# Index heads summed by sign matrices on TensorE, the block mask inside the contraction, three ET buffers

### What does this kernel compute?

```python
def indexer(q_b, qi, ki, wi):                    # dsa_branch, per block of 128 queries
    logits = jnp.einsum('bthd,bsd->bths', qi_b, ki) * (IDX_DIM ** -0.5)      # 4 index heads
    score = jnp.einsum('bths,bth->bts', jax.nn.relu(logits), wi_b)
    score = jnp.where(key_pos[None, None, :] <= t[None, :, None], score, NEG)
    _, idx = lax.top_k(score, 256)
    ...
    p = masked_softmax(s, mask)                  # attention over the 256 gathered keys

def selected_branch(q, ks, vs, sel_idx):         # 16 of 64 blocks of 64 keys per query and group
    ...
    mask = (kpos <= t[None, :, None, None])[:, :, :, None, :]
    s = jnp.einsum('btgrd,btgkd->btgrk', q_b, k_sel) * ATTN_SCALE
    p = masked_softmax(s, mask)

def hybrid_layer(...):
    h = rms_norm(x, norm_gain)
    proj = jnp.einsum('bsd,dc->bsc', h, w_in)
    ...                                          # q/k norms and rope on every branch
    o_nsa = g[..., 0:1] * o_cmp + g[..., 1:2] * o_sel + g[..., 2:3] * o_win
    o_nsa = o_nsa.reshape(B, S, NSA_WIDTH) * jax.nn.silu(z_n)
    o_dsa = dsa_branch(q_d, k_d, v_d, qi_r, ki_r, wi) * jax.nn.silu(z_d)
    mixed = jnp.concatenate([o_nsa, o_dsa], axis=-1)
    return x + jnp.einsum('bsc,cd->bsd', mixed, w_out)
```

### Which lines change?

The index query is multiplied by the magnitude of its head's weight before the logits, and four diagonal matrices with the weights' signs are made on GpSimd. After the relu TensorE adds the four heads by matmuls with these matrices, with the causal masks, into FF (a "sum" job per 1024 keys), and VectorE only copies the sum to SC. From tile 8 on, one relu in four of each full 1024 keys goes to VectorE, and there are four RR buffers, not two. For sel, queries and block mask lie in one 128-row operand QMT for each group, and the keys lie beside a block indicator in KT, so that one 128-deep matmul gives masked scores. ET has three buffers, not two. The key layout gets a fifth part, and the transposes of the mask and of the queries into QMT are eight, not one.

```diff
 
 TANH_FROM = 7
+
+
+
+RELU_ON_VECTOR_FROM = 8
+
+
+def index_pieces(j):
+
+    pieces = []
+    for c, w in enumerate(spans(j)):
+        for half in range((w + 511) // 512):
+            pieces += [("idx", j, 2 * c + half, pair) for pair in range(2)]
+        pieces.append(("sum", j, c, 0))
+    return pieces
+
+
+def on_vector(key):
+    kind, j, ch, pair = key
+    return kind == "idx" and j >= RELU_ON_VECTOR_FROM and ch % 2 == 1 and pair == 1
 
...
     at_ = d0
     if nxt_:
-        for k_ in range(2 * nchunks(i_ + 1)):
+        for k_, piece_ in enumerate(index_pieces(i_ + 1)):
             at_ = min(d0 + k_, last_)
-            put(at_, "idx", i_ + 1, k_ // 2, k_ % 2)
+            put(at_, *piece_)
     at_ = min(max(at_, s0 - 4), last_)
...
             continue
         JOB[key] = len(JOB)
-        if kind in ("idx", "z"):
+        if kind in ("idx", "sum", "z"):
             BEFORE[key] = [k for k in in_bank if k]
...
 
 
-PAIR = {}
 READ = {}
-n_ = 0
+SUMMED = {}
+RELUED = {}
 for key_ in JOB:
-    if key_[0] == "idx":
-        PAIR[key_[1:]] = len(PAIR)
-    if key_[0] != "out":
-        n_ += 1
-    READ[key_] = n_
+    if key_[0] == "sum":
+        SUMMED[key_] = len(SUMMED) + 1
+    elif key_[0] == "idx" and on_vector(key_):
+        RELUED[key_] = len(RELUED) + 1
+    elif key_[0] != "out":
+        READ[key_] = len(READ) + 1
 
 
 def build():
-    nc = bass.Bass("TRN2", target_bir_lowering=False)
+    nc = bass.Bass("TRN2", target_bir_lowering=False, dynamic_dma_scratch_size=1024)
 
...
         ktmp2_b = sbuf(es, "ktmp2b", [128, 8, 64])
         gcs = sbuf(es, "gcs", [128, 2, 128])
-        qr = [sbuf(es, "qr%d" % w, [128, 4, 2, 64], BF16) for w in range(2)]
+        QM = [sbuf(es, "QM%d" % k, [128, 4, 4, 64], BF16) for k in range(2)]
+        qrd = sbuf(es, "qrd", [128, 4, 2, 64], BF16)
+        signs = [sbuf(es, "signs%d" % k, [128, 4, 128], BF16) for k in range(2)]
+        wmag = sbuf(es, "wmag", [128, 2, 4])
         qirot = sbuf(es, "qirot", [128, 4, 64], BF16)
...
         with ExitStack() as es2:
             SC = sbuf(es2, "SC", [128, S_LEN])
-            e4 = sbuf(es2, "e4", [128, 16, 128], BF16)
             junk8 = sbuf(es2, "junk8", [128, S_LEN], U8)
-            RR = [junk8[:, k * 2048:(k + 1) * 2048].bitcast(BF16).rearrange("p (a b) -> p a b", b=512) for k in range(2)]
+            RR = [sbuf(es2, "RR%d" % k, [128, 2, 512], BF16)[:] for k in range(2)]
+            RR += [junk8[:, k * 2048:(k + 1) * 2048].bitcast(BF16).rearrange("p (a b) -> p a b", b=512) for k in range(2)]
             negd = sbuf(es2, "negd", [128, S_LEN], BF16)
             xr = sbuf(es2, "xr", [128, 1024])
             mixT = sbuf(es2, "mixT", [128, 8, 128], BF16)
-            nsel = sbuf(es2, "nsel", [128, 2, 64], BF16)
-            nselT = sbuf(es2, "nselT", [128, 4, 128], BF16)
+            QMT = sbuf(es2, "QMT", [128, 2, 512], BF16)
             Zs += [sbuf(es2, "Zs%d" % k, [128, 1024], BF16) for k in (1, 2)]
-            ET = [sbuf(es2, "ET%d" % k, [128, 2, 512], BF16) for k in range(2)]
+            ET = [sbuf(es2, "ET%d" % k, [128, 2, 512], BF16) for k in range(3)]
             cmpneg = sbuf(es2, "cmpneg", [128, 256], BF16)
...
                 for h in range(2):
                     rows = slice(64 * h, 64 * h + 64)
-                    m = mm(FF[:, h, 0:w], QiT[rows, pair, :], KT[rows, 3, ch * 512:ch * 512 + w], True, True)
+                    m = mm(FF[:, h, 0:w], QiT[rows, pair, :], KT[rows, 4, ch * 512:ch * 512 + w], True, True)
+                m.then_inc(p_F, 1)
+
+            def sum_job(key):
+
+                _, j, c, _ = key
+                n = nkeys(j)
+                bank_free(key)
+                for half in range((spans(j)[c] + 511) // 512):
+                    ch = 2 * c + half
+                    w = min(512, n - ch * 512)
+                    first, last = ch == 0, ch * 512 + w == n
+                    for pair in range(2):
+                        source = ("idx", j, ch, pair)
+                        if on_vector(source):
+                            e.wait_ge(v_R, RELUED[source])
+                        else:
+                            e.wait_ge(a_F, READ[source])
+                        for h in range(2):
+                            m = mm(FF[:, half, 0:w], signs[j % 2][:, 2 * pair + h, :], RR[2 * half + pair][:, h, 0:w],
+                                   pair == 0 and h == 0, pair == 1 and h == 1 and not first and not last)
+                    if first:
+                        m = mm(FF[:, half, 0:128], ident, mab[:, 0:128], False, not last)
+                    if last:
+                        m = mm(FF[:, half, w - 128:w], ident, mab[:, 128:256], False, True)
                 m.then_inc(p_F, 1)
...
                 elif kind == "nsT":
                     e.wait_ge(v_nsel, 2 * j + 2)
-                    transpose_job((kind, j, w), [nsel[:].rearrange("p g b -> p (g b)")])
+                    transpose_job((kind, j, w), [QM[j % 2][:, r, 2 * g:2 * g + 2, :].rearrange("p a d -> p (a d)")
+                                                 for g in range(2) for r in range(4)])
                 elif kind == "qT":
                     e.wait_ge(g_qr, 2 * j + w + 1)
-                    transpose_job((kind, j, w), [qr[w][:, r, :, :].rearrange("p g d -> p (g d)") for r in range(4)])
+                    both = qrd[:] if w else QM[j % 2][:, :, 1:3, :]
+                    transpose_job((kind, j, w), [both[:, r, :, :].rearrange("p g d -> p (g d)") for r in range(4)])
                 elif kind == "mxT":
                     e.wait_ge(g_mix, j + 1)
                     transpose_job((kind, j, w), [mixed[:, c * 128:(c + 1) * 128] for c in range(8)])
                 elif kind == "out":
                     e.wait_ge(a_F, READ["mxT", j, 0])
                     project_job((kind, j, w), half, mixT, wOb, 512 * w, 512, 2)
+                elif kind == "sum":
+                    sum_job((kind, j, w, half))
                 else:
...
                     e.wait_ge(v_negd, i + 1)
                     e.wait_ge(a_F, READ["qT", i, 1])
-                    keys, Q = KT[:, 2, ks], QdT[i % 2]
+                    keys, Q = KT[:, 3, ks], QdT[i % 2]
                     masks = [[(negd[:, ks], i4[:])]] * 2
                 else:
-                    e.wait_ge(d_e4, 16)
+                    e.wait_ge(d_e4, 32)
                     e.wait_ge(a_F, READ["nsT", i, 0])
-                    keys, Q = KT[:, 0, ks], QnT[i % 2]
                     for g in range(2):
-                        rows = slice(64 * g + 32 * (kt // 16), 64 * g + 32 * (kt // 16) + 32)
-                        masks[g] = [(e4[rows, kt % 16, :], nselT[rows, :, :].rearrange("p r q -> p (r q)"))]
                         if kt == 0:
...
                 for g in range(2):
                     rows = slice(64 * g, 64 * g + 64)
-                    m = mm(P[:, g, :], keys[rows, :], Q[rows, :, :].rearrange("p r q -> p (r q)"), True, not masks[g])
+                    if kind == "sel":
+                        m = mm(P[:, g, :], KT[:, g, ks], QMT[:, g, :], True, not masks[g])
+                    else:
+                        m = mm(P[:, g, :], keys[rows, :], Q[rows, :, :].rearrange("p r q -> p (r q)"), True, not masks[g])
                 for k in range(len(masks[0])):
...
                         v = Vaug[:, kt, {"sel": 0, "win": 1, "dsa": 2}[kind], g, :]
                     for r in range(4):
-                        m = mm(OO[:, g, r * width:(r + 1) * width], ET[s % 2][:, g, r * 128:(r + 1) * 128], v,
+                        m = mm(OO[:, g, r * width:(r + 1) * width], ET[s % 3][:, g, r * 128:(r + 1) * 128], v,
                                first and r == 0, last and r == 3)
...
                 e.wait_ge(p_F, JOB[key] + 1)
                 if kind == "idx":
-                    m, n = PAIR[key[1:]], min(512, nkeys(j) - w * 512)
-                    e.wait_ge(v_negd, j)
-                    if m >= 2:
-                        e.wait_ge(v_R, 2 * (m - 1))
-                    act(RR[m % 2][:, :, 0:n], FF[:, :, 0:n], AF.Relu).then_inc(a_F, 1)
+                    n = min(512, nkeys(j) - w * 512)
+                    if w % 2:
+                        e.wait_ge(v_negd, j)
+                    act(RR[2 * (w % 2) + key[3]][:, :, 0:n], FF[:, :, 0:n], AF.Relu).then_inc(a_F, 1)
                     return
...
                 for kind, j, w, half in pieces:
                     if kind == "idx":
-                        read_out_job((kind, j, w, half))
+                        if not on_vector((kind, j, w, half)):
+                            read_out_job((kind, j, w, half))
                     elif kind == "z":
                         if (w, half) == (1, 1):
                             read_out_job((kind, j, 0))
-                    elif kind != "out" and half == 1:
+                    elif kind not in ("out", "sum") and half == 1:
                         read_out_job((kind, j, w))
...
```

(97 more changed lines are left out.)

1 line of the change is left out of this document (removed).

### What did one profiled run look like?

The page is one execution under the profiler, slowest core; times in us unless marked ns, Lnnn a source line. Parts: engine busy times, 40 slices in busy tenths (PEclk is TensorE's granted clock), DMA queues, the critical chain, the costliest instruction groups (busy, mean ns, idle before and its releaser), DMA issues.

```text
span 1601.0 us, 36297 instructions; the slowest of 8 cores (1590.6 to 1601.0 us)
## 1 busy us (share of the span) xinstructions
PE 1232.4 (77%) x10974; PEld 620.5 (39%) x11124; DVE 1141.4 (71%) x1895; ACT 1120.0 (70%) x1434; POOL 724.7 (45%) x854
## 2 busy tenths in 40 slices
PE   2788886757778778687878787878878878879795
PEld 1455554423333334243434343434334343344342
DVE  2666664278767787787979797887969879779400
ACT  3777763456566767677777877778687786787774
POOL 2568755777766565381726171532505325020201
PEclk9988887877787989899999999999999899898888
DMA  7677756100100110101000001010000100000001
GB/s 215 162 176 178 178 130 159 44 18 18 45 31 15 45 32 2 45 2 45 16 30 16 30 2 45 2 45 2 16 31 1 45 1 2 30 2 2 28 1 41
DMA packets 37608, 77.08 MB, mean 48 GB/s; under 512 B 6832, under 2 KB 16048, under 8 KB 37168
## 3 DMA queue, kind: packets, MB, share of 16 engines
q1 hardware_dynamic: 37424, 74.75, 17.3%
HBM read 66.34 MB, written 8.39 MB: 47 GB/s over the span
## 4 chain that ended last, share of the span: by engine, by line
DVE 32%; PE 27%; issue 16%; ACT 15%; POOL 6%; DMA 3%; DVEq 1%; SPq 1%; ACTq 0%; POOLq 0%
DVE s_junk L1302 14%; PE p_pp L619 13%; ACT s_ET L895 8%; PE p_ff L619 8%; PE p_oo L619 5%; ACT s_junk L895 3%; DVE s_SC L1115 3%; DVE s_thr L1112 2%; DVE s_kbufa L1107 2%; DVE s_krota L1107 2%; POOL s_ktmpb L1458 2%; POOL s_ktmp2a L1437 1%; DVE s_junk L1277 1%; DVE s_ktmpa L1107 1%; DMA s_xta<-x_all 1%
## 5 line engine op out<-in xcount | busy, mean ns | idle before, releaser
L895 ACT ACTIVATE s_ET<-p_pp 128x1024 bf16<-128x1024 f32 x644 | 650.3, 1025 | 155.1 <-PE p_oo L619 151.1
L1302 DVE TENSOR_SCALAR_CACHE_REDUCE s_junk<-s_SC,s_thr 128x512 uint8<-128x512 f32 (+14 forms) x165 | 429.6, 2604 | 18.8 <-DVE s_thr L1112 1.4
L619 PEld LDWEIGHTS p_oo<-s_Vaug,s_ET 128*128 128x128 bf16 x4960 | 227.9, 101 | 176.4 <-issue 108.4
L619 PE MATMUL p_oo<-s_Vaug,s_ET 128*128 128x65 bf16 x4960 | 271.2, 200 | 8.7 <-ACT s_OcmpA L895 5.8
L1115 DVE SCALAR_TENSOR_TENSOR s_SC<-s_junk,s_wi,s_SC 128x512 f32<-128x512 bf16 (+1 forms) x213 | 165.0, 775 | 78.2 <-ACT s_junk L895 62.2
L1458 POOL TENSOR_TENSOR s_OselA<-s_OselA,s_cfB 128x512 f32<-128x512 f32 x16 | 16.7, 1043 | 417.3 <-DVE s_SC L1107 266.7
L619 PE MATMUL p_pp<-s_QnT,s_KT 64*128 64x512 bf16 x696 | 144.8, 410 | 58.2 <-ACT s_ET L895 55.4
L619 PE MATMUL p_pp<-s_QdT,s_KT 64*128 64x512 bf16 x544 | 114.7, 411 | 85.6 <-ACT s_ET L895 54.5
L619 PE MATMUL p_pp<-s_i,s_negd 128*128 128x512 bf16 x482 | 162.4, 410 | 11.0 <-issue 10.1
L895 ACT ACTIVATE s_junk<-p_ff 128x1024 bf16<-128x1024 f32 (+1 forms) x142 | 139.5, 982 | 41.1 <-PE p_ff L619 25.2
L619 PE MATMUL p_ff<-s_wQb,s_xhb 128*128 128x512 bf16 (+1 forms) x592 | 146.1, 378 | 21.6 <-ACT s_xhb L895 14.4
(11 more groups left out here) (180 smaller groups left out, 2050.7 us busy)
## 6 DMA issues: line engine op xcount, KB each, us to landing
s_xta<-x_all SPq DMA_DIRECT2D x32, 512.0 KB, 6.2
s_wst<-wQ SPq DMA_DIRECT2D x32, 291.5 KB, 5.6
s_wst<-w SPq DMA_DIRECT2D x32, 256.0 KB, 5.3
s_xt<-x_own SPq DMA_DIRECT2D x16, 512.0 KB, 3.7
s_xr<-x_own SPq DMA_DIRECT2D x16, 512.0 KB, 3.7
y<-s_xr SPq DMA_DIRECT2D x16, 512.0 KB, 2.9
s_wst<-wO SPq DMA_DIRECT2D x16, 256.0 KB, 4.6
s_csa<-cs_all SPq DMA_DIRECT2D x32, 64.0 KB, 2.2
```

The costliest lines, as they stand in the source:

```text
L619: return e.matmul(out, lhsT=lhsT, rhs=rhs, start=start, stop=stop, skip_group_check=True)
L895: return e.activation(out=out, in_=in_, func=func, **kw)
L1302: e.tensor_scalar(out=junk8[:, 0:n], in0=SC[:, 0:n], scalar1=thr[:, 0:1], scalar2=None, op0=ALU.is_ge, op1=ALU.add, accum_out=thr[:, 1:2]) ...
```

### How fast was the old version?

| | |
|---|---|
| time, median of 3 runs | 1603.39 us (1600.72 to 1603.39) |
| profiled execution, slowest core | 1601.0 us (cores 1590.6 to 1601.0) |
| busy TensorE, VectorE, ScalarE, GpSimd | 1232.4, 1141.4, 1120.0, 724.7 us |
| chain that ended last | VectorE 32%, TensorE 27%, issue 16%, ScalarE 15%, GpSimd 6% |
| granted TensorE clock, mean of the slowest core | 0.900 |

### What was predicted before the run?

The prediction took neither TensorE nor ScalarE as full, each waiting for the other with two ET buffers. Terms -60 -25 -15 -15 +35 +7 = -73 gave 1530 us, between 1490 and 1572, chance 0.92 faster.

### What happened to the run time?

Slower: a run takes 5.0% more time than it did.

| | before | after |
|---|---|---|
| time, median | 1603.01 us (1600.72 to 1603.39, 4 runs) | 1681.04 us (1679.88 to 1690.26, 4 runs) |
| ratio, 95% interval | | 1.050 (1.0475 to 1.0526) |
| profiled execution, slowest core | 1601.0 us | 1688.2 us |
| busy TensorE, VectorE, ScalarE, GpSimd | 1232.4, 1141.4, 1120.0, 724.7 us | 1249.4, 1011.2, 1097.0, 753.4 us |
| chain that ended last: VectorE, TensorE | 32%, 27% | 40%, 26% |

The account below looks back on a forecast made before the run.

Parts of the forecast that it names:

- The third buffer: Third ET buffer: value matmuls leave the loop of exp, scores, exp; 0.1 of the 0.23 us wait a step, -60 us.
- the mask in the contraction: Sel scores: gains nothing, as half-depth score and mask matmuls pair in one slot and two full-depth ones take the same two.
- the key copies and the transposes: Wider key copies and eight transposes for the mask: +7 us.
- masks earlier: VectorE loses four passes a chunk, so of the 29.4 us before dsa scores that mask_keys ends, about -25 us.
- fewer stalls: VectorE without its four passes a chunk: about -15 us of stalls behind the relus.
- fewer relus on ScalarE: Relus moved from ScalarE to VectorE: 24 us of work, say -15 us.
- the matmuls: TensorE gains 284 sign matmuls at 0.22 us, +62 us, of which about 35 shows beside exp plus relu.
- The way to the other side: TensorE already the limit: third buffer gives nothing, sums cost 0.34 us each, +97, total 1615 us; chance of slower 0.05.

### Why the forecast of a gain was wrong

The main cause of the measured 1681.0 us against 1603.0: the sums on TensorE lengthened the stage in which the next query tile's keys are scored, and that stage lies in the loop that sets the period of every tile, from one dsa mask over scoring and bisection to the next mask. With the sums alone put back on VectorE, and all else of the change kept, the kernel took 1600.4 us. In the traces of core 2 the 15 scoring stages grew from 467.2 to 554.6 us in sum, while the searches stayed as they were (720.5 and 719.9 us).

Why the stage grew: the index logits, their sum and its copy all use the one PSUM pair FF. Before, an idx job came every 2 us, paced by ScalarE's exp and relu (1.02 us each), and VectorE's four passes per chunk ran beside them on SBUF. After, the relu (1.22 us), the eight sign matmuls (1.9 us with the causal mask) and the copy (1.22 us) stand in series between the last logits of 1024 keys and the first of the next: 5.71 us. With three of four sign matmuls left out both dies were 35 us faster in their medians (1658.6 us on the slowest core, at a lower granted clock); with the late relus on ScalarE the kernel took 1679.9, and with each sum in the step of the next idx job 1684.4, so neither of those is the cause. How the other 46 us or so divide among the hand-overs, the copy and the matmuls that are left was not tried, nor was a PSUM pair for the sums alone.

The forecast of 1530 us had two halves. The third buffer, the mask in the contraction, the key copies and the transposes were to give 53 us, and gave 3. The four terms that belong to the sums on TensorE (masks earlier, fewer stalls, fewer relus on ScalarE, against the matmuls) were to give 20 us net, and cost 81. Step by step:

- *The mask that dsa waits for is worth 29.4 us, so its loop is worth about 25.* This is the step that failed, with the price of the sums below that hangs on it. The wait was small because the two paths were nearly even, not because the loop had slack: in nine of the 15 tiles TensorE waited for the mask, in the other six it came up to 8.3 us after it. The mask of tile 10, for one, ended at 972.85 us and the first dsa score began at 973.21, after 2.5 us of waiting. Two paths that end together leave a small wait at the meeting, and a gain on one alone still buys little. The sums then made the loop longer instead of shorter, and TensorE's wait for the mask rose from 29.4 to 93.4 us on core 2. With one bisection pass of 11 left out (TensorE's and ScalarE's work unchanged) the kernel with the sums on VectorE went from 1600.4 to 1544.5 us, in one execution. The forecast should have taken the loop as a sum of its own, scoring plus search, and asked what the change does to each term: the search was untouched, and the scoring was paced by ScalarE and FF, not by VectorE's passes.
- *The third ET buffer gives 60 us.* The mechanism is real: the wait for the value matmuls went from 151.1 to 1.0 us with the buffer alone, but the time fell only by 8.7 us (1594.7 against 1603.4). The exps then waited for scores instead (115.9 us), the last mask came only 2.7 us earlier, and TensorE's wait for the mask stayed at 29.5 us. So the objection that TensorE is nearly full may hold in part here; how much of the missing 51 us goes to TensorE's own work and how much to the mask loop is open.
- *Without its weighted passes VectorE saves others 15 us of stalls behind the relus.* The relief was there (1141.4 to 1011.2 us busy), but it bought nothing, since VectorE then stood idle for FF: 168.6 us before the copies and 167.2 before the relus, against 78.2 us before the weighted passes. The passes had been overlapped with the logits that feed them. The forecast also counted 34 copies of a sum; there are 39.
- *The sums add 62 us to TensorE, of which 35 show.* With what belongs to them they cost 80.6 us. The slot of 0.22 us for a sign matmul was right (four of them took 0.86 us at full clock); the estimate priced the matmuls alone, and put at nothing that they stand in series with relu and copy and hold FF until VectorE has copied.
- *The late relus moved from ScalarE give 15 us.* They gave nothing: 1681.0 us with them on VectorE, 1679.9 on ScalarE.
- *The mask in the contraction gains nothing, as half-depth matmuls run in pairs side by side, and the wider copies and eight transposes cost 7 us.* The net was nearly right, the reasoning not: together they took the kernel with the third buffer from 1594.7 to 1600.4 us. But two full-depth matmuls do not take the same two slots as two half-depth pairs. At full clock a sel step of before had its four score matmuls in two slots of 0.32 us (starts 1546.51, 1546.83, 1547.15 with the third buffer alone), and of after its two full-depth ones in one of 0.42 us:

```profile
1546.51 0.39 PE L619 MATMUL p_pp<-s_QnT,s_KT 64*128 64x512 bf16 x2
1546.83 0.39 PE L619 MATMUL p_pp<-s_nselT,s_e 32*128 32x512 bf16 x2
1547.15 0.42 PE L619 MATMUL p_oo<-s_Vaug,s_ET 128*128 128x65 bf16 x8
```

```profile
1552.56 0.59 PE L645 MATMUL p_pp<-s_QMT,s_KT 128*128 128x512 bf16 x2 [0.40 <-ACT s_ET L953]
1552.98 0.41 PE L645 MATMUL p_oo<-s_Vaug,s_ET 128*128 128x65 bf16 x8
```

(The first fence is the kernel with the third buffer alone, the second the one with the sums back on VectorE, both timelines after the last mask.) That is 0.64 against 0.42 us a step. Behind the last mask it counted: 96.3 us to the end with it, 102.9 without. Ahead of it the eight transposes made each scoring stage longer (3.9 us between two idx jobs around them, not 3.4), and the last mask came 10.4 us later. The Trainium skill, TensorEngine Tiling (Array Packing), section Theoretical Speedup, gives "Up to 2×" for a contraction of 64 or less; here a half-depth pair took 0.32 us where two full-depth matmuls took 0.42, a gain of 1.3.
- *The way to the other side was a TensorE at its limit, 1615 us.* The side was right, and the third buffer did give little; but the reason misses the 81 us, since TensorE's busy share fell from 77% to 74% and it waited longer for the mask.

Busy shares alone would not have found the loop either. The Trainium skill, Perfetto Trace Analysis, section Identifying the Most-Contended Engine, would start with the engine of the highest occupancy, and names other measures than busy time for TensorE; here TensorE was highest and VectorE second (1232.4 and 1141.4 us), the change lowered VectorE's busy time by 130 us, and the time rose by 78. The measurement decides: the limit was a loop through several engines, VectorE in the search, ScalarE (later the series through FF) in the scoring. The Trainium skill, Perfetto Trace Analysis, section Optimization Strategies, looks to the engines that block the critical path while TensorE idles, and the trace agrees with it: TensorE's wait for the mask rose from 29.4 to 93.4 us (core 2).

### What carries over to other kernels?

Before moving work between engines, lay out the loop that repeats (here mask end, scoring, search, next mask) and write each stage's length by its time stamps; a small wait at its end can mean that two paths are even, and then a gain on one path alone is worth little while a loss on either counts in full. Work that overlaps with its own producer, like passes on SBUF behind relus, may cost less than a faster form that goes back through the producer's PSUM buffer: count the hand-overs in series, not the busy time. A cheap test of what sets the pace is to take one small repeated unit off the suspected loop and see whether all of its time comes back.

### What did the runs show of the hardware?

- Two half-depth matmuls of 512 columns on different row halves took a slot of 0.32 us, neither the 0.42 us of two full-depth ones nor half of it.
- A read of 128x1024 f32 from PSUM took VectorE 1.22 us (copy or relu) and ScalarE 1.02 us (exp or relu).
- The granted clock differed between dies and between executions of one kernel. With three of four sign matmuls left out it was 0.896 and 0.841 in the medians of the dies, against 0.917 and 0.888 with all of them; but one of ten executions of the kernel with the sums on VectorE also had 0.851 to 0.862 on cores 0 to 3 and 0.901 to 0.920 on the others, so the lower clock need not come from the edit. In that execution the cores took 1597.6 to 1600.4 us and 1592.3 to 1598.3 us: there the lower clock cost a few us at most. Behind the last mask the changed kernel took 103.6 us on a core that was granted 0.77 and 96.6 us on one granted 0.92 (1688.2 and 1677.0 us in all). The rows, of core 4 and core 0:

```profile
1585.00:1688.00 103.00, 84.69 (x780) 44.04 (x779) 10.84 (x31) 68.36 (x70) 14.30 (x13) 0.77 0.08 27
```

```profile
1581.00:1677.00 96.00, 73.35 (x766) 41.27 (x778) 10.70 (x31) 67.81 (x70) 14.32 (x13) 0.92 0.08 29
```

Columns are the stretch and its length, busy us of TensorE, its weight loads, VectorE, ScalarE and GpSimd, the granted clock, the DMA share and GB/s. Behind the last mask, where no mask is waited for, the clock did count. Why it differs between dies is left open.
